# Split activations at new byte distances from the split weights

**Trace summary.** One profiled execution on the slowest core, in us unless ns is written; L12 is line 12 of the kernel. 1 busy time (PEld: TensorE's weight loads), 2 busy tenths in 40 slices (PEclk: granted clock), 3 DMA queues, 4 the chain that ended last, 5 costly groups with the idle time before them and its releaser, 6 DMA issues.

```text
span 1738.0 us, 29616 instructions
## 1 busy us (share of the span) xinstructions
PE 1673.2 (96%) x12356; PEld 1552.6 (89%) x12356; DVE 1258.4 (72%) x1813; ACT 875.1 (50%) x1241; POOL 21.8 (1%) x39
## 2 busy tenths in 40 slices
PE   2999999998999999999999999999999999999998
PEld 2999889987999889989989998999889989989996
DVE  6777879987787666666768875787666666768653
ACT  4555466654444365665473344534365665464432
POOL 0000000000000000000000000000000000000000
PEclk9999999999999999999999999999999999999999
DMA  9868646777677944755548786677744746537552
GB/s 384 309 254 247 241 168 236 208 294 280 217 290 280 289 171 170 209 191 200 214 146 290 283 240 241 229 282 288 291 162 169 220 180 214 205 147 272 186 179 108
DMA packets 70933, 398.92 MB, mean 230 GB/s; under 512 B 8208, under 2 KB 8464, under 8 KB 36112
## 3 DMA queue, kind: packets, MB, share of 16 engines
q1 hardware_dynamic: 67392, 386.06, 63.1%
q0 software_dynamic: 2976, 9.47, 1.6%
q10 hardware_dynamic: 432, 1.50, 0.2%
HBM read 395.92 MB, written 1.08 MB: 228 GB/s over the span
## 4 chain that ended last, share of the span: by engine, by line
PE 80%; DVE 6%; ACT 5%; DMA 3%; DVEq 2%; issue 2%; ACTq 1%; SPq 1%
PE lin L429 17%; PE lin L430 17%; PE lin L431 17%; PE att L564 17%; DVE lo L1179 3%; ACT hi L816 2%; PE att L667 2%; PE lin L467 2%; DMA raw<-in_w 2%; PE lin L469 2%; DMA ada_w<-in_ada 2%; PE lin L477 2%; DVEq L1508 1%; PE pt L694 1%; SPq L355 1%
## 5 line engine op out<-in xcount | busy, mean ns | idle before, releaser
L1179 DVE TENSOR_TENSOR lo<-raw,hi 128x2048 fp32r<-128x2048 f32 x262 | 600.1, 2291 | 288.6 <-ACT hi L816 288.4
L429 PE MATMUL lin<-h_hi,hi 128*128 128x256 f32 x2480 | 699.2, 282 | 2.4 <-DVE work L1503 1.6
L430 PE MATMUL lin<-h_lo,hi 128*128 128x256 f32 x2480 | 691.9, 279 | 0.0
L431 PE MATMUL lin<-h_hi,lo 128*128 128x256 f32 x2480 | 691.9, 279 | 0.0
L816 ACT ACTIVATE hi<-raw 128x2048 fp32r<-128x2048 f32 x262 | 500.5, 1911 | 209.7 <-PE att L564 133.6
L429 PEld LDWEIGHTS lin<-h_hi,hi 128*128 128x128 f32 x2480 | 466.3, 188 | 5.3 <-issue 5.1
L430 PEld LDWEIGHTS lin<-h_lo,hi 128*128 128x128 f32 x2480 | 466.3, 188 | 1.1 <-issue 1.0
L431 PEld LDWEIGHTS lin<-h_hi,lo 128*128 128x128 f32 x2480 | 466.1, 188 | 0.0
L1195 DVE CUSTOM_DVE_ANT_0 ada_w<-ada_w,cs 128x1024 f32<-128x1024 f32 x179 | 218.0, 1219 | 18.7 <-DMA ada_w<-in_ada 18.6
L1032 ACT ACTIVATE work<-lin 128x256 f32<-128x256 f32 x88 | 33.9, 385 | 280.1 <-PE lin L431 271.9
L564 PE MATMUL att<-hi,act_hi 128*128 128x512 f32 x440 | 135.6, 389 | 0.2 <-DVE lo L1179 0.2
(11 more groups left out here) (266 smaller groups left out, 2015.5 us busy)
## 6 DMA issues: line engine op xcount, KB each, us to landing
raw<-in_w SPq DMA_DIRECT2D x269, 1024.0 KB, 4.8
ada_w<-in_ada SPq DMA_DIRECT2D x179, 512.0 KB, 5.2
ada_s<-in_ada SPq DMA_DIRECT2D x13, 512.0 KB, 16.5
bias<-in_bias POOLq DMA_DIRECT2D x16, 256.0 KB, 4.7
ffn_row<-rows POOLq DMA_DIRECT2D x5, 512.0 KB, 9.7
x<-in_x ACTq DMA_DIRECT2D x1, 1024.0 KB, 6.8
dcon<-in_dcon SPq DMA_DIRECT2D x1, 1024.0 KB, 6.9
ra<-rows POOLq DMA_DIRECT2D x2, 512.0 KB, 5.0
```

Source lines behind the costliest of these rows:

```text
L429: mm(out, w_hi, a_hi, start=start, stop=False, skip_group_check=skip)
L430: mm(out, w_hi, a_lo, start=False, stop=False, skip_group_check=skip)
L431: return mm(out, w_lo, a_hi, start=False, stop=stop, skip_group_check=skip)
L1179: tt(lo[c % SPLIT][:], raw[:, c % RAW, :], hi[c % SPLIT][:].bitcast(F32), ALU.subtract).then_inc(*s_lo.up(c))
```

**Timings so far.**

| what | value |
|---|---|
| median of 3 runs | 1740.6 us (1739.4 to 1741.92) |
| profiled execution: time, span | 1739.8 us, 1738.0 us |
| granted TensorE clock, mean | 0.997 |
| TensorE matmul busy | 1673.2 us (96%), 12356 instructions |
| TensorE weight load busy | 1552.6 us (89%) |
| VectorE busy | 1258.4 us (72%) |
| ScalarE busy | 875.1 us (50%) |
| chain that ended last | PE 80%, DVE 6%, ACT 5%, DMA 3% |

**Reference program.**

```python
h = rmsnorm(x, g_mix[i]) * (1 + scale1) + shift1
proj = h @ w_in[i]                       # q, k, v and the gates
...
merged = jax.nn.sigmoid(ga) * ya + jax.nn.sigmoid(gb) * yb      # ya = oa @ w_branch_dil, ...
x = x + gate1 * (merged @ w_out[i])
h2 = rmsnorm(x, g_ffn[i]) * (1 + scale2) + shift2
u = depthwise_conv_seq(h2 @ w_up[i], conv_w[i], conv_b[i])
...
def swiglu(h, w_gate, w_up, w_down):
    return (jax.nn.silu(h @ w_gate) * (h @ w_up)) @ w_down
```

**Patch.** The six tiles get a few words of room at their front and begin that far into it. h_hi begins 16 bytes past a multiple of 512, h_lo 40, br_hi 4, br_lo 60, obr_hi 80 and obr_lo 136, if the room of each tile is rounded up to 32 bytes. A spacer of 448 bytes behind `h_lo` moves all tiles that follow by 512 bytes in all, so that `act_hi` and `act_lo` keep their distance from the weights modulo 512. No instruction is added or taken away.

```diff
+H_PAST, BR_PAST, OBR_PAST = (4, 2), (1, 7), (20, 10)
...
         sb("h_shift", [P, 72])
-        h_hi = sb("h_hi", [P, KT, SEQ], F32R)
-        h_lo = sb("h_lo", [P, KT, SEQ], F32R)
+
+        def past(name, tiles, words, scope=ctx):
+
+            return sb(name, [P, words + tiles * SEQ], F32R, scope)[:, words:].rearrange("p (a t) -> p a t", a=tiles)
+
+        h_hi = past("h_hi", KT, H_PAST[0])
+        h_lo = past("h_lo", KT, H_PAST[1])
+        sb("work_shift", [P, 112])
...
-            br_hi = sb("br_hi", [P, 12, SEQ], F32R, scope)
-            br_lo = sb("br_lo", [P, 12, SEQ], F32R, scope)
+            br_hi = past("br_hi", 12, BR_PAST[0], scope)
+            br_lo = past("br_lo", 12, BR_PAST[1], scope)
...
-            obr_hi = sb("obr_hi", [P, 8, SEQ], F32R, scope)
-            obr_lo = sb("obr_lo", [P, 8, SEQ], F32R, scope)
+            obr_hi = past("obr_hi", 8, OBR_PAST[0], scope)
+            obr_lo = past("obr_lo", 8, OBR_PAST[1], scope)
```

**Outcome.** Slower: a run takes 0.64% more time than it did.

The changed kernel took 1751.56 us (median of 4 runs, 1750.12 to 1752.58) against 1741.26 us before in the same runs. The ratio is 1.0064, with a 95% interval of 1.005 to 1.0077, so it is slower by 10 us. The profiled execution has a span of 1749.6 us against 1738.0 us, at the same granted clock (0.997), with the same 12,356 matmuls.

A forecast was written before the change was run, and what follows sets the result against it. TensorE was taken to bound the kernel where h and the branches are read; 5 to 17 us lost on h_lo, 0 on h_hi, at most 1.9 back, sum 3 to 17, taken as 9: 1750 us, range 1728 to 1775.

The forecast's parts named there:

- about 7,600 of them: Matmuls streaming h and the branches, taken to lie on the path; 1 ns on each is 7.6 us.
- the price, taken from two rows: Estimated 2 to 6.6 ns on each h_lo matmul, from before-trace comparisons at 256 and 512 columns.
- the tile that it was laid on: h_lo, at 8 bytes farthest from its old distance: about 2,530 matmuls, 5 to 17 us of loss.
- the distance between a stream and the weights loaded meanwhile: In TensorE matmuls, this distance modulo 64 bytes was to set how stream and next weight load overlap; sum 3 to 17 us.
- that zero: h_hi, streamed at distance 48 bytes from the weights, was counted at 0 loss.
- 6.6 ns: At 512 columns, 233.4 ns with h holding the weights, 32 bytes off, against 226.8 ns with other activations, 0 off.
- The 1.9 us: Most that could come back, if the 288 matmuls of the three output projections lose their 6.6 ns.
- The 2 ns beside it: At 256 columns, token-major form 281 ns against feature-major 279 ns; the low end of the estimated price.

**Why the time came out as predicted, and why the reason did not.**

**The main cause.** The streamed tiles begin at new places, and TensorE then starts the next matmul later. In the change the three matmuls of a product with h, which begins 16 bytes (high part) and 8 bytes (low part) past a multiple of 32, took 353.4 ns instead of 350.4, 2,480 times (7.5 us); those with the branches of the last two layers, 4 and 28 bytes past one, 359.7 ns instead of 350.3, 224 times (2.1 us); the opening matmuls of the stages give the other 1.7 us. That is 11.3 of 11.6 us. With both tiles of h put back the kernel took 1742.76 us against 1740.78 us, and the loss on the branches alone was left.

**What about the new places costs.** That a stream off a multiple of 32 bytes costs is shown at 40 bytes, where a product with h took 364.9 ns, and fits the 359.7 ns of the branches: both lie above the 340.0 to 353.3 ns that such products took in the feed-forward stages when all six tiles were moved by 32 bytes. For h in the change it is not shown. Its 353.4 ns is also what a product took in two of the four feed-forward stages of that kernel, with every stream at a multiple of 32 (116.83 us for 992 matmuls, against 116.94 us in the change). The 8 us on h may therefore be the price of a start off 32 bytes, or a slower rhythm that a start on 32 bytes can have as well.

**What bounds the kernel.** The forecast held that the matmuls streaming h and the branches lie on the path, about 7,600 of them, so that 1 ns on each is 7.6 us. This held. Each stage of 992 such matmuls grew from 115.73 to 116.94 us, and nothing on other engines took it up.

**The size.** The forecast was 1750 us and the result 1751.56 us. The agreement is luck for the most part, since both steps that gave the size fell: the price, taken from two rows whose difference has another cause, and the tile that it was laid on.

**The mechanism: the distance between a stream and the weights loaded meanwhile.** The forecast held that this distance, modulo 64 bytes, sets how well a stream and the next weight load overlap. This step failed. With all six tiles 40 bytes on, the kernel took 1777.03 us. With the weights and the activations of the down projections 40 bytes on as well, so that every distance was the old one, it still took 1773.81 us, where the theory asked for 1741. With the weights alone 40 bytes on, every distance of a stream of h changed and its matmuls lost nothing (114.64 us for the 992), while the down projections, which stream those weights, rose from 226.8 to 235.0 ns a matmul. At 40 bytes the loss follows the start of the stream. Distance, or the loaded block's own place, has a smaller say: restoring the distances took 4.5 ns of 14.5 off the three matmuls of a product, and with all six tiles 32 bytes on, at another distance and on 32 bytes, the kernel took 1734.44 us, 6 us less than before.

**Which tile pays.** The prediction put the loss on h_lo, as the tile farthest from its old distance, and counted h_hi at zero, with no row for that zero. Neither came out so. With the 8 bytes of h_lo taken away, h_hi still 16 bytes off, the three matmuls of a product kept 353.3 ns. Where only h_hi streams (480 opening matmuls) it lost 1.4 ns each, and where only h_lo streams (240 of them) 4.1 ns; that is 118.3 and 120.9 ns a matmul, against 117.8 at the slowest with all six tiles 32 bytes on. How the loss within the three matmuls divides between the tiles stays open: after the 8 bytes were gone h_lo lay 32 bytes from its old place, where a product can take 353.3 ns without any offset of h_hi.

**The price, read from two rows before.** The prediction took 6.6 ns from a comparison: 233.4 ns in the output projections, which load h, and 226.8 ns in the down projections, which load other activations at another distance from the weights. After the change the output projections load h at new distances and still take 22.41 us for 96 matmuls, and 22.41 us again with h 32 bytes on. So that difference was never one of distance; what it is stays open. The 1.9 us that the prediction hoped to get back there did not come for the same reason. The 2 ns beside it were read from durations (281 and 279 ns), which contain the pipeline.

**Legal is not free.** With all six tiles 40 bytes on, the kernel took 1777.03 us against 1740.78 us, 36 us more. The Trainium skill, page "SBUF — State Buffer", section "Operand start alignment", lets an fp32 operand start at any multiple of 4 bytes and says of its rule: "This is about legality, not speed". The runs bear out that caveat, since the rule allows 40 bytes. The Trainium skill's same page, section "Door 1: The DMA port swizzle", speaks of 16-byte lines in SBUF within which consecutive accesses run at full bandwidth. Whether a stream that begins on such a line but off a multiple of 32 bytes, as h_hi does in the change, is free, no run here shows.

**What stays open.** Whether h pays for its 16 and 8 bytes or for a slower rhythm; a kernel with h_hi alone 16 bytes on and all else in its old place was not run. Also why a new start is paid by some pairs of streams and not by others: in the changed kernel the gap from h_hi to h_lo fell from 116.9 to 116.5 ns while that from h_hi to h_hi rose from 116.7 to 119.1; the branches of the first block, 16 and 8 bytes past a multiple of 32, paid next to nothing (350.6 ns against 350.1 for three matmuls), whereas h at 16 and 8 bytes paid 3.0; and with all tiles 32 bytes on the same branches took 353.4 ns. So off 32 bytes is where the losses were found, not a rule that every such offset pays. The offsets 4, 8, 16 and 28 bytes were not run one by one.

**What to carry to other kernels.**

When matmuls follow each other without a gap, keep the start of every streamed operand at a multiple of 32 bytes: with the streams 40 bytes past their old place each 256-column matmul here took 4 to 5 ns more than 117, and no instruction and no wait shows it except the distance from start to start. Attribute such a loss by moving one operand at a time, and once the loaded one alone: the side that becomes slow names the operand. Hold the slow kernel against a second aligned place too, and stage by stage: at multiples of 32 bytes alone, three matmuls here took anything from 340.0 to 353.3 ns. Two rows that differ in more than one respect, as the two projections did, are no price for either respect.

**What the runs showed of the hardware that was not expected.**

- A loaded block may lie 40 bytes past its old place, off 32 bytes, at no cost to the matmul that streams past it; the streams of h even fell from 116.7 to 115.6 ns when only the weights were moved.
- At 512 columns a stream 40 bytes on cost the down projections 6.4 ns where the activations were moved too, and 8.2 ns where they were not. The output projections, of the same shape but at 233.4 ns from the beginning, paid nothing when the weights alone were moved (22.41 us for 96).
- With the six tiles 32 bytes on, the 992-matmul stretch of one feed-forward stage took 116.83 us and that of another 112.42 us, 117.8 and 113.3 ns a matmul; before, all four took 115.73 us. So there are faster and slower rhythms at the same offsets, and 113.3 ns is within reach of these matmuls.
